# A hybrid transformer block on eight cores: no low parts on GpSimd from the fox output projection on, and two weight blocks multiplied as plain fp32

### What does this kernel compute?

```python
h = rms_norm(x, g_mix); proj = h @ w_in
ya = fox_attention(qa, ka, va, logf_a)                 # 8 heads of 64, causal
yb = head_layer_norm(mlstm_chunkwise(...)) * sigmoid(ob)    # 4 heads of 128
merged = sigmoid(ga) * (ya @ w_fox_out) + sigmoid(gb) * (yb @ w_mlstm_out)
x = x + merged @ w_o                                   # 512->1024, 512->1024, 1024->1024
h2 = rms_norm(x, g_ffn)
x = x + (silu(h2 @ w_gate) * (h2 @ w_up)) @ w_down     # 1024 -> 2816 -> 1024
```

### What does the change do?

From the fox projection on, `_on_pool` says no for every slot: those that GpSimd made go to VectorE, at the same places in slot order. ml 0 to 3 and wo 4 to 7 join WHOLE: TensorE multiplies them from W_raw by an unsplit copy of the activations (ybT, mT_late), one fp32 product for each half. So their high parts go from ScalarE, their low parts and the low parts ybT_lo and half of mT_lo from VectorE. A whole slot's raw buffer is given back by whole_used, after the right half. The ring of eight split buffers no longer counts these eight slots; ScalarE makes the high part of gate 0 before mix_hi(1) instead of wo 4 to 6.

```diff
 
-WHOLE = range(FIRST["qb"], FIRST["qb"] + 4)
+WHOLE = [FIRST[name] + s for name, steps in (("qb", range(4)), ("ml", range(4)), ("wo", range(4, 8))) for s in steps]
+WHOLE_COUNT = {n: i + 1 for i, n in enumerate(WHOLE)}
 SPLIT = [n for n in range(N_SLOTS) if n not in WHOLE]
 ORDER = {n: i for i, n in enumerate(SPLIT)}
...
-POOL_SINGLE = [FIRST[name] + s for name, s in (("va", 2), ("va", 3), ("fox", 2), ("ml", 0), ("wo", 0),
-                                               ("wo", 2), ("wo", 4), ("wo", 6), ("gate0", 0), ("gate0", 2))]
+POOL_SINGLE = [FIRST[name] + s for name, s in (("va", 2), ("va", 3))]
 
 
 def _on_pool(n):
-    if n < FIRST["kb"] or FIRST["fox"] <= n < FIRST["gate0"] + 4 or n == FIRST["qa"] + 3:
+    if n >= FIRST["fox"]:
+        return False
+    if n < FIRST["kb"] or n == FIRST["qa"] + 3:
         return n in POOL_SINGLE
-    if FIRST["ob"] <= n < FIRST["fox"]:
-        return True
-    return n % 2 == 1 if n < FIRST["ob"] else n % 3 == 1
+    return True if n >= FIRST["ob"] else n % 2 == 1
...
-                ybT_hi = sb("ybT_hi", [P, ML_KT, P], F32R, where=merge)
-                ybT_lo = sb("ybT_lo", [P, ML_KT, P], F32R, where=merge)
+                ybT = sb("ybT", [P, ML_KT, P], where=merge)
...
-                mT_hi = sb("mT_hi", [P, KT, P], F32R, where=late)
-                mT_lo = sb("mT_lo", [P, KT, P], F32R, where=late)
+                mT_hi = sb("mT_hi", [P, KT // 2, P], F32R, where=late)
+                mT_lo = sb("mT_lo", [P, KT // 2, P], F32R, where=late)
+                mT_late = sb("mT_late", [P, KT // 2, P], where=late)
+                sb("mT_", [P, KT // 2 * P], where=late)
...
+        def wait_whole(engine, n):
+
+            engine.wait_ge(whole_used, WHOLE_COUNT[n])
...
+            def whole_half(n, k, act_t, bank, c, first, last_):
+
+                cols = slice(c * BLOCK, (c + 1) * BLOCK)
+                return pe.matmul(PS[:, bank + c, :], act_t[:, k, :], raw(n)[:, cols], start=first, stop=last_)
...
-            pe.wait_ge(yT_lo, 2)
+            pe.wait_ge(ybT_set, 1)
             for c in range(2):
                 for k in range(ML_KT):
                     n = FIRST["ml"] + k
                     if c == 0:
-                        wait_split(pe, n)
+                        pe.wait_ge(raw_in[RAW_AT[n]], 16 * RAW_TIMES[n])
                     elif k == ML_KT - 2:
                         turn_mix(0)
-                    last = row_half(n, k, ybT_hi, ybT_lo, 4, c, k == 0, k == ML_KT - 1)
+                    last = whole_half(n, k, ybT, 4, c, k == 0, k == ML_KT - 1)
                     if c == 1:
-                        last.then_inc(slot_used, 1)
+                        last.then_inc(whole_used, 1)
...
-                            pe.wait_ge(mT_lo_set, 2)
-                        wait_split(pe, n)
+                            pe.wait_ge(mT_hi_set, 2)
+                        if n in WHOLE_COUNT:
+                            pe.wait_ge(raw_in[RAW_AT[n]], 16 * RAW_TIMES[n])
+                        else:
+                            wait_split(pe, n)
                     elif k == KT - 2:
                         turn_h2(0)
-                    last = row_half(n, k, mT_hi, mT_lo, 2, c, False, k == KT - 1)
-                    if c == 1:
-                        last.then_inc(slot_used, 1)
+                    if n in WHOLE_COUNT:
+                        last = whole_half(n, k - KT // 2, mT_late, 2, c, False, k == KT - 1)
+                        if c == 1:
+                            last.then_inc(whole_used, 1)
+                    else:
+                        last = row_half(n, k, mT_hi, mT_lo, 2, c, False, k == KT - 1)
+                        if c == 1:
+                            last.then_inc(slot_used, 1)
...
-            for n in range(FIRST["fox"] + 3, FIRST["ml"] + 2):
-                split_hi(n)
+            split_hi(FIRST["fox"] + 3)
             act.wait_ge(yb_turn, 1)
-            act.activation(ybT_hi[:].rearrange("p k t -> p (k t)"), PS[:, 6, :], ACT.Copy).then_inc(yT_hi, 1)
-            for n in range(FIRST["ml"] + 2, FIRST["wo"] + 2):
+            act.activation(ybT[:].rearrange("p k t -> p (k t)"), PS[:, 6, :], ACT.Copy).then_inc(ybT_set, 1)
+            for n in range(FIRST["wo"], FIRST["wo"] + 2):
                 split_hi(n)
...
-                act.activation(mT_hi[:, 4 * c:4 * c + 4, :].rearrange("p k t -> p (k t)"), PS[:, c, :], ACT.Copy,
+                act.activation((mT_hi, mT_late)[c][:].rearrange("p k t -> p (k t)"), PS[:, c, :], ACT.Copy,
...
             mix_hi(0)
-            for n in range(FIRST["wo"] + 3, FIRST["wo"] + 7):
-                split_hi(n)
+            split_hi(FIRST["wo"] + 3)
+            split_hi(FIRST["gate0"])
             mix_hi(1)
-            for n in range(FIRST["wo"] + 7, FIRST["gate0"] + 4):
+            for n in range(FIRST["gate0"] + 1, FIRST["gate0"] + 4):
                 split_hi(n)
...
-            lo(*unit("fox", 2, 4), *unit("ml", 0, 2))
-            dve.wait_ge(yT_hi, 2)
-            dve.tensor_tensor(ybT_lo[:].rearrange("p k t -> p (k t)"), PS[:, 6, :],
-                              ybT_hi[:].rearrange("p k t -> p (k t)").bitcast(F32), ALU.subtract).then_inc(yT_lo, 1)
-
-
-            lo(*unit("ml", 2, 4))
+            lo(*unit("fox", 2, 4))
...
-            def mix_lo(c):
-                part = slice(4 * c, 4 * c + 4)
-                dve.wait_ge(mT_hi_set, c + 1)
-                dve.scalar_tensor_tensor(mT_lo[:, part, :].rearrange("p k t -> p (k t)"), PS[:, c, :], 0.5,
-                                         mT_hi[:, part, :].rearrange("p k t -> p (k t)").bitcast(F32), ALU.mult,
+            def mix_lo():
+                dve.wait_ge(mT_hi_set, 1)
+                dve.scalar_tensor_tensor(mT_lo[:].rearrange("p k t -> p (k t)"), PS[:, 0, :], 0.5,
+                                         mT_hi[:].rearrange("p k t -> p (k t)").bitcast(F32), ALU.mult,
                                          ALU.subtract).then_inc(mT_lo_set, 1)
...
-            mix_lo(0)
+            mix_lo()
             lo(*unit("wo", 0, 2))
             branches(1)
             lo(*unit("wo", 2, 4))
-            mix_lo(1)
-            lo(*unit("wo", 4, 8))
...
-            lo(*range(FIRST["ob"], N_SLOTS))
+            lo(*range(FIRST["ob"], FIRST["fox"]))
...
-                if m in WHOLE:
-                    sp.wait_ge(whole_used, m - FIRST["qb"] + 1)
+                if m in WHOLE_COUNT:
+                    wait_whole(sp, m)
```

More of the change, by code:

```diff
@@ L380, in hybrid_block @@
         fox_mm = sem("fox_mm")
-        yb_turn, mix_set, mix_turn, mT_hi_set, mT_lo_set = (sem("yb_turn"), sem("mix_set"), sem("mix_turn"),
+        yb_turn, ybT_set, mix_set, mix_turn, mT_hi_set, mT_lo_set = (sem("yb_turn"), sem("ybT_set"), sem("mix_set"), sem("mix_turn"),
                                                             sem("mT_hi_set"), sem("mT_lo_set"))
@@ L1480, in branches @@
                 else:
-                    wait_used(dve, FIRST["ml"] + 3)
+                    wait_whole(dve, FIRST["ml"] + 3)
                 dve.wait_ge(fill_out, 4 + c)
@@ L1513, in residual @@
                 else:
-                    wait_used(dve, FIRST["wo"] + KT - 1)
+                    wait_whole(dve, FIRST["wo"] + KT - 1)
                 dve.tensor_tensor(x2[:, cols], x_own[:, cols], PS[:, 2 + c, :], ALU.add).then_inc(x2_set, 1)
```

### What does the profiler show before the change?

The page is one execution under the profiler, slowest core; times in us unless marked ns, Lnnn a source line. Parts: engine busy times, 40 slices in busy tenths (PEclk is TensorE's granted clock), DMA queues, the critical chain, the costliest instruction groups (busy, mean ns, idle before and its releaser), DMA issues.

```text
span 451.5 us, 5177 instructions; the slowest of 8 cores (447.5 to 451.5 us)
## 1 busy us (share of the span) xinstructions
PE 420.2 (93%) x2035; PEld 347.6 (77%) x2035; DVE 287.1 (64%) x292; ACT 229.5 (51%) x265; POOL 178.8 (40%) x97
## 2 busy tenths in 40 slices
PE   5999899999999999999889999979589769999997
PEld 4788678888888888888678899957367548888895
DVE  2460522916994148831988864597989987876861
ACT  4466715400213423316867772458459727676750
POOL 4060221011021109870856342545826815445440
PEclk9999989999999999999999999979999968888888
DMA  7999630021112165010674558388677789998001
GB/s 192 275 293 305 195 135 6 2 93 48 46 46 66 39 212 197 2 46 23 215 248 167 187 187 237 154 310 284 228 236 276 279 281 322 334 340 308 0 1 46
DMA packets 22144, 77.45 MB, mean 172 GB/s; under 512 B 2756, under 2 KB 3156, under 8 KB 22120
## 3 DMA queue, kind: packets, MB, share of 16 engines
q1 hardware_dynamic: 21816, 76.77, 51.4%
q0 software_dynamic: 304, 0.35, 0.7%
HBM read 76.52 MB, written 0.52 MB: 171 GB/s over the span
## 4 chain that ended last, share of the span: by engine, by line
PE 68%; DVE 17%; DMA 8%; SPq 3%; ACT 2%; issue 2%; DVEq 0%; ACTq 0%
DVE W_lo L405 7%; PE PS L424 6%; PE PS L426 6%; PE PS L425 6%; DMA W_raw<-w_slots 4%; PE PS L682 4%; PE PS L684 4%; PE PS L683 4%; PE PS L802 3%; PE PS L803 3%; PE PS L804 3%; PE PS L439 3%; PE PS L437 3%; DMA xT<-x_by_dim 3%; PE PS L438 3%; PE PS L613 2%
## 5 line engine op out<-in xcount | busy, mean ns | idle before, releaser
L405 POOL TENSOR_TENSOR W_lo<-W_raw,W_hi 128x1024 fp32r<-128x1024 f32 x58 | 152.2, 2631 | 185.7 <-ACT W_hi L875 185.7
L875 ACT ACTIVATE W_hi<-W_raw 128x1024 fp32r<-128x1024 f32 x121 | 125.3, 1056 | 103.3 <-PE PS L684 21.1
L405 DVE TENSOR_TENSOR W_lo<-W_raw,W_hi 128x1024 fp32r<-128x1024 f32 x63 | 108.7, 1753 | 49.9 <-ACT W_hi L875 49.8
L424 PE MATMUL PS<-W_hi,actT_hi 128*128 128x512 f32 x128 | 49.9, 390 | 0.0
L426 PE MATMUL PS<-W_hi,actT_lo 128*128 128x512 f32 x128 | 49.8, 389 | 0.0
L425 PE MATMUL PS<-W_lo,actT_hi 128*128 128x512 f32 x128 | 49.8, 389 | 0.0
L802 PE MATMUL PS<-W_hi,h_hi 128*128 128x512 f32 (+1 forms) x96 | 38.9, 406 | 1.5 <-DVE W_lo L405 1.5
L804 PE MATMUL PS<-W_hi,h_lo 128*128 128x512 f32 (+1 forms) x96 | 38.1, 396 | 0.0
L803 PE MATMUL PS<-W_lo,h_hi 128*128 128x512 f32 (+1 forms) x96 | 38.0, 396 | 0.0
L483 PE MATMUL PS<-W_hi,actT_hi 128*128 128x512 f32 x64 | 25.2, 394 | 4.4 <-DVE actT_lo L1143 4.4
L424 PEld LDWEIGHTS PS<-W_hi,actT_hi 128*128 128x128 f32 x128 | 24.0, 188 | 5.7 <-issue 0.8
(11 more groups left out here) (251 smaller groups left out, 790.4 us busy)
## 6 DMA issues: line engine op xcount, KB each, us to landing
W_raw<-w_slots SPq DMA_DIRECT2D x125, 512.0 KB, 5.7
X<-x SPq DMA_DIRECT2D x8, 512.0 KB, 11.9
xT<-x_by_dim SPq DMA_DIRECT2D x7, 512.0 KB, 10.8
W_raw<-w_slots SPq DMA_DIRECT2D x2, 256.0 KB, 4.7
g_ffn_bc<-g_ffn SPq DMA_DIRECT2D x1, 512.0 KB, 4.9
x_own<-x SPq DMA_DIRECT2D x1, 512.0 KB, 7.0
G_raw<-w_gates SPq DMA_DIRECT2D x1, 448.0 KB, 8.0
xT<-x_by_dim SPq DMA_DIRECT2D x1, 384.0 KB, 6.5
```

The source lines that it names most:

```text
L405: return engine.tensor_tensor(lo, raw(n), hi.bitcast(F32), ALU.subtract)
L424: pe.matmul(PS[:, t, :], actT_hi[:, k, tok], hi[:, cols], start=k == 0, stop=False)
L875: act.activation(parts(n)[0], raw(n), ACT.Copy).then_inc(hi_set, 1)
```

### What were the times without the change?

| what | us |
|---|---|
| three runs: median (lowest to highest) | 452.66 (450.43 to 456.62) |
| profiled execution, span of the slowest core | 451.5 |
| profiled execution, spans of the eight cores | 447.5 to 451.5 |

### Faster or slower?

Change in run time: -5.0%.

The changed kernel takes 430.73 us (median of 4 runs, 428.82 to 432.41), against 452.73 us for the kernel before beside it (4 runs, 450.43 to 456.62): the ratio is 0.950, with a 95% interval from 0.946 to 0.954. The forecast was 438 with 433 to 442 as its own range.

A forecast was written before the change was run, and what follows sets the result against it. The FFN was taken to have two close limits, TensorE's matmuls at clock 0.81 and VectorE's low parts at 1.00. FFN start 326.0 + 107.6 + 3.2 tail gives span about 437, time 438 (433 to 442; whole range 425 to 448).

The forecast's parts named there:

- part 1: Low parts from fox on: 21 more for VectorE at 1.13 us, 24 us more work, undisturbed with GpSimd idle.
- rival C: FFN: VectorE becomes the bound, its low parts staying at 1.753 us; time 458; chance 0.06.
- part 2: ml 0 to 3, wo 4 to 7: fp32 products at 0.95 us cost TensorE 4.2 us; no gain by itself.
- part 3: Head, first fox to first FFN matmul: 37.2 us becomes 30.4, so the FFN starts at 326.0, 6.8 us earlier.
- part 4: FFN: 107.6 us, mostly at clock 0.81, with 2.0 us of waits, 7.9 us less than before.
- Rival A: FFN at full clock: time 427.5; chance 0.16.
- part 5: Weight loads: later refills stay hidden, cost 0 in the forecast, 1 to 2 us at full clock.

The follow-up runs named there:

- Experiment 1: Kernel before with no GpSimd low parts from the fox projection on; ml and the last half of w_o stay split: 435.39 us, ratio 0.945.
- experiment 3: Changed kernel with every third FFN low part given back to GpSimd from the fifth gate slot on: 441.43 us, ratio 0.961 to the kernel before.
- experiment 2: Changed kernel with GpSimd's low parts of the other slots given back, so only the plain fp32 products remain: 446.94 us, ratio 0.965 to the kernel before.
- Experiment 4: Changed kernel with five low parts moved earlier on VectorE: 436.11 us, ratio 0.935 to the kernel before.

### Why was the prediction right, and where it was wrong?

The mechanism behind the forecast was right, the clock of its largest term was not, and a start 6.3 us later than forecast hid about half of that error. That the total fell into the whole range owes something to luck.

- **GpSimd and VectorE take turns, so removing low parts from GpSimd speeds up VectorE** (part 1): shown. Experiments 1 and 3 put the gain of the FFN at full clock on it, and the rows of xs_own and of the convolution show it on instructions that are no low parts. The size was right too: low parts at 1.227 us in a row of 64, and rival C, which had them stay at 1.75 because of DMAs or ScalarE, fell, since they sped up while the DMAs moved more (289 GB/s over the FFN, against 231 on core 6 of before).
- **fp32 products at 0.95 us** (part 2): mis-sized. Eight records in 3.43 us, four in 1.72, is 0.86 for a product (chain of waits of after: start, us, what), below my lower end of 0.88. It made 16 x 0.09 = 1.5 us of difference. Both ends were too high, probably because scaling up from 131 columns multiplies a fixed part of a short product, and the product of four rows was a bound only.

```profile
308.85 3.43 PE PS L694 x8
...
312.98 1.72 PE PS L694 x4
```

- **"It can't gain by itself"** (part 2): held to be a matter of TensorE alone, and there it is true (16 x (0.86 - 0.69) = 2.7 us of cost). But experiment 2 gains 5.6 us in the head at one clock (36.4 to 30.85) with GpSimd still at work: eight low parts fewer for two engines that exclude each other are worth more than 2.7 us. The two halves are not additive: from 36.4 us in the head without half clock, the fp32 half alone gives 30.85, the GpSimd half alone 32.15, both together 29.55.
- **The head at 30.4** (part 3): measured 29.5 to 29.6, 0.85 less. The fp32 price alone would have made it 1.5 less and the waits 0.4 less; the transposes and turns that I put at 2.0 took about 3.1 (29.55 less 11.0, 13.7 and 1.7), which takes 1.1 back. Of the four waits, fox 1 was 0.31 (0.45 predicted), fox 2 0.48 (0.6), wo 0 0.92 (0.75), wo 2 under 0.3 (0.35). The half clock near 300 went, as expected, but it had cost about 1 us and not 3: in the profile of before it lengthened the head to 37.2 to 37.6 us from 36.4.
- **The start of the head** (part 3): this step was missing. I took it over from the profile of before, 295.60, for the slowest core. In the profile of after it was 301.95. The start isn't a constant of the kernel: it varies over 8 us in the profile of before and 12 in that of after, and in before the core that started last (299.92) had 1.00 in the FFN and was not the one that ended last. With one clock on all cores the last to start is the last to end. In the sum, this was worth 6.3 us.
- **The FFN at 0.81** (part 4): this is the step that failed. I wrote 107.6 us, from 372 matmuls of 0.263; it ran at 1.00 in 95.8. My error was to read 0.81 as something that dense work brings with it, when cores 6 and 7 of the same trace had run the same stage at 1.00. Rival A had the right number for it: 93.7 + 2.0 + 1.5 = 97.2, measured 95.8. I gave it 0.16 where the two cores and the 226 us at 1.00 in the earlier trace rows should have given it far more. Experiment 2 shows that one profile can have both. The rule of the Trainium skill (TensorE: Matmul & The Clock Gate, Part 1), which I cited for 0.81 once three cores of a die run dense matmuls, isn't borne out by the profile of after: eight cores were dense for 95.8 us at 1.00. A whole die at a low clock does occur: two executions had it on cores 0 to 3, one of the kernel before (494.83 us, means of 0.81 to 0.87) and one of experiment 3 (483.44 us).
- **Waits in the FFN** (part 4): 2.0 predicted, one of 1.35 us found, at the first up slot, where I had put 1.5.
- **The DMAs** (part 5): 0 in the forecast, 1 to 2 us at full clock. The changed kernel has no wait over 0.3 us behind 336.54 on core 4, so this cost nearly nothing yet (95.8 less 93.7 and 1.35 leaves 0.8). Experiment 4 shows how near it is.
- **Why the total came out near.** The forecast's span of 437 was off by -11.8 in the FFN, -0.9 in the head and +6.3 at the start, which makes 430.6. Two errors of different kinds, a clock and a start, went against each other by luck; for the FFN alone I was 12% off.

What stays open: why a core is granted 0.81 in one execution and not in the next, and whether the change makes it rarer. No experiment here was made to separate the two. The counts of the executions behind the experiments lean to yes, and don't single out GpSimd: all seven executions of the kernel before had cores with a mean granted clock of 0.95 or less, of the variants 3 of 8 without GpSimd's low parts in the FFN (experiments 1 and 4) and 3 of 9 with them (experiments 2 and 3). An idle time put into the changed kernel, reads and writes of GpSimd with no low part behind them, and taking the low parts beside the convolution away from GpSimd were not tried.

### What carries over to other kernels?

Before giving an engine a share of another's work, look for one instruction of a fixed shape on the second engine whose duration has two values; if the long one equals the short one and what was left of the first engine's instruction, the two run in turn, and their times add. Price the sum, not the larger of the two: here 2.4 us on GpSimd bought 1.1 us on VectorE. And when cores of one trace differ in clock in the same stage, work out the forecast for both clocks and for the last core to start.

### What I had not expected of the hardware

- A VectorE product of 128x128 took 2.49 us instead of 0.34 beside a GpSimd low part of 2.50 us, and a GpSimd low part took 4.96 instead of 2.4 us where VectorE was first: exclusion by whole instructions, in both directions, decided by who is first, and by a row of twelve short instructions as by one. A spread of 4.3 to 10.1 us in one stretch of code follows from it.
- A VectorE operation with an input in PSUM kept its duration beside GpSimd (glu, 690 ns beside 706), one with two large inputs in SBUF went from 692 to 2132 ns.
- All eight cores kept 1.00 through 95.8 us of an FFN with TensorE busy for 94.64 of 96 us, while the profiled execution of the less dense kernel before was granted 0.81 on six of them.
- Plain fp32 products of 512 columns took 0.86 us each, 3.7 times a 0.229 us product of the split form, so plain fp32 costs only 1.25 times three split products, with no splitting work beside it.
